# RMS norm in a two-layer decoder: sums of squares by a block of ones into one full bank, root and reciprocal in that bank

### Which function is being tuned?

```python
def rms_norm(x, g):
    xf = x.astype(jnp.float32)
    y = xf * lax.rsqrt(jnp.mean(xf * xf, axis=-1, keepdims=True) + RMS_EPS)
    return (y * g).astype(x.dtype)

for layer in range(2):
    h = rms_norm(x, norm_mix_g[layer])
    q, k, v, u, gates = split(h @ w_in[layer])          # 1024 -> 4096
    y_a = moba_attention(q, k, v) @ w_branch_a[layer]   # 8 heads of 64, block-sparse
    y_b = multiscale_pool(u, ...) @ w_branch_b[layer]
    g = sigmoid(gates)
    x = x + (g[0] * y_a + g[1] * y_b) @ w_out[layer]
    h = rms_norm(x, norm_ffn_g[layer])
    x = x + conv_gated_mlp(h, w_up[layer], ...)         # 2 x 2816, conv of 3, w_down
return rms_norm(x, norm_final_g)
```

### What was edited?

The column of ones becomes a block of 128x128 ones. It is the stationary operand of `stat` now, and a row of squares (128x512) the moving one: eight products sum the rows of a chunk into a whole bank, with the sum of a token in all 128 partitions. Bank 6 serves even chunks and bank 7 odd ones. `spread` and the `rstd` tiles are gone: ScalarE takes the root of the 128x512 bank in place, VectorE the reciprocal in place, and the scaling reads the bank. Between projections, `stat` of row m-2 of a chunk stands after the projection of row m, and rows 6 and 7 after row 0 of the next chunk; the scalings of chunk c-1 come two at a time behind the adds of rows 2 to 5. At the start, rows are summed as their squares are done.

```diff
@@ -282,12 +282,10 @@
         pv = per("pv", [128, NPV], F32)
         cb = per("cbs", [128, NCB], BF16)
         wpl = per("wpl", [128, L, 4, 128], BF16)
-        rstd = [per("rstd%d" % i, [128, 4], F32) for i in range(2)]
         ring = [per("ring%d" % i, [128, 8, 128], BF16) for i in range(RING)]
         ident = cb[:, CB_ID:CB_ID + 128]
         tri = cb[:, CB_TRI:CB_TRI + 128]
-        ones1 = cb[:, CB_ONE:CB_ONE + 1]
-        identf = pv[:, PV_ID:PV_ID + 128]
+        ones = cb[:, CB_ONE:CB_ONE + 128]
         lt = cb[:, CB_LT:CB_LT + 64].rearrange("p (n m) -> p n m", n=8)
 
         o = top[0]
@@ -438,26 +436,16 @@
                 pe.wait_ge("tile", key)
                 return ring[index[key] % RING]
 
-            def stat(n, c):
-                i = c % 2
-                claim(6, "root", n, c)
-                pe.wait_ge("cb")
-                pe.wait_ge("sq", n, c, 7)
-                for j in range(4):
-                    for kc in range(8):
-                        ins = t.matmul(bank(6, j, j + 1), sq[:, i, kc, j * 128:(j + 1) * 128], ones1,
-                                       start=(j == 0 and kc == 0), stop=(kc == 7), skip_group_check=True)
-                ins.then_inc(pe.sem, pe.mark("stat", n, c))
-
-            def spread(n, c):
-                i = c % 2
-                claim(7, "h", n, c, 7)
-                pe.wait_ge("pv")
-                pe.wait_ge("rstd", n, c)
-                for j in range(4):
-                    ins = t.matmul(bank(7, j * 128, (j + 1) * 128), rstd[i][:, j:j + 1].to_broadcast([128, 128]),
-                                   identf, start=True, stop=True)
-                ins.then_inc(pe.sem, pe.mark("spread", n, c))
+            def stat(n, c, *rows):
+
+                b = 6 + c % 2
+                for kc in rows:
+                    if kc == 0:
+                        claim(b, "h", n, c, 7)
+                    pe.wait_ge("cb")
+                    pe.wait_ge("sq", n, c, kc if n > 0 else kc // 2)
+                    t.matmul(bank(b), ones, sq[:, c % 2, kc, :], start=(kc == 0), stop=(kc == 7)).then_inc(
+                        pe.sem, pe.mark("stat", n, c, kc))
 
             def project(w, n, c, b, lo=0, hi=8):
                 pe.wait_ge("h", n, c, 7)
@@ -487,9 +475,7 @@
                         if c == 3:
                             used(l, kind, 0)
                     if l > 0 and c == 0:
-                        stat(n, 3)
-                    if l > 0 and c == 1:
-                        spread(n, 3)
+                        stat(n, 3, 6, 7)
                 for item in order:
                     kind = item[0]
                     if kind == "S":
@@ -618,10 +604,10 @@
                         used(l, kind, m)
 
             def between_norms(n, c, m):
-                if m == 1 and c > 0:
-                    stat(n, c - 1)
-                if m == 3 and c > 0:
-                    spread(n, c - 1)
+                if m >= 2:
+                    stat(n, c, m - 2)
+                if m == 0 and c > 0:
+                    stat(n, c - 1, 6, 7)
 
             def out_proj(l):
                 n = FFN[l]
@@ -667,11 +653,8 @@
                                     claim(4 * part + c, "tap", l, i, part, 1 if c else 0)
                                     ins = project(w, n, c, 4 * part + c)
                                 ins.then_inc(pe.sem, pe.mark("up", l, i, part, hf))
-                                if (i, hf) == (0, 0):
-                                    if part == 0:
-                                        stat(n, 3)
-                                    else:
-                                        spread(n, 3)
+                                if (i, hf, part) == (0, 0, 0):
+                                    stat(n, 3, 6, 7)
                                 if hf == 1:
                                     used(l, "up", col)
                     if p < 2:
...
                 gates(l)
                 out_proj(l)
                 ffn(l)
-            stat(LAST, 3)
-            spread(LAST, 3)
+            stat(LAST, 3, 6, 7)
 
         def scalar_program():
             a = act.e
 
             def root(n, c):
-                i = c % 2
                 act.wait_ge("pv")
-                act.wait_ge("stat", n, c)
-                if c >= 2:
-                    act.wait_ge("spread", n, c - 2)
-                a.activation(rstd[i][:, :], bank(6, 0, 4), AF.Sqrt, bias=pv[:, PV_EPS:PV_EPS + 1],
+                act.wait_ge("stat", n, c, 7)
+                a.activation(bank(6 + c % 2), bank(6 + c % 2), AF.Sqrt, bias=pv[:, PV_EPS:PV_EPS + 1],
                              scale=1.0 / D).then_inc(act.sem, act.mark("root", n, c))
 
             def square(n, c, kc):
                 i = c % 2
                 if c >= 2:
-                    act.wait_ge("stat", n, c - 2)
+                    act.wait_ge("stat", n, c - 2, 7)
                 act.wait_ge("add", n, c, kc)
                 a.activation(sq[:, i, kc, :], xs[:, c, kc, :], AF.Square).then_inc(
                     act.sem, act.mark("sq", n, c, kc))
@@ -775,8 +753,8 @@
                 for c in range(NCH):
                     for m in range(8):
                         square(n, c, m)
-                        if m == 1 and c > 0:
-                            root(n, c - 1)
+                    if c < 3:
+                        root(n, c)
 
             def ffn(l):
                 pb = l * PV_L
@@ -804,10 +782,10 @@
             for c in range(NCH):
                 for j in range(4):
                     if c >= 2:
-                        act.wait_ge("stat", 0, c - 2)
+                        act.wait_ge("stat", 0, c - 2, 7)
                     act.wait_ge("x", c, j)
                     a.activation(sq[:, c % 2, 2 * j:2 * j + 2, :], xs[:, c, 2 * j:2 * j + 2, :], AF.Square).then_inc(
-                        act.sem, act.mark("sq", 0, c, 2 * j + 1))
+                        act.sem, act.mark("sq", 0, c, j))
                 root(0, c)
             for l in range(L):
                 mixer(l)
@@ -820,14 +798,14 @@
             v = dve.e
 
             def invert(n, c):
-                i = c % 2
+                b = 6 + c % 2
                 dve.wait_ge("root", n, c)
-                v.reciprocal(rstd[i][:, :], rstd[i][:, :]).then_inc(dve.sem, dve.mark("rstd", n, c))
-
-            def scale_rows(n, c):
+                v.reciprocal(bank(b), bank(b)).then_inc(dve.sem, dve.mark("rstd", n, c))
+
+            def scale_rows(n, c, lo=0, hi=8):
                 dve.wait_ge("pv")
-                dve.wait_ge("spread", n, c)
-                for kc in range(8):
+                dve.wait_ge("rstd", n, c)
+                for kc in range(lo, hi):
                     out = hs[:, c, kc, :]
                     if n == LAST:
                         out = yst[c % 2][:, kc, :]
@@ -835,8 +813,9 @@
                             dve.wait_ge("y", c - 2, kc // 2)
                     if n > 0:
                         dve.wait_ge("add", n, c, kc)
-                    v.scalar_tensor_tensor(out, xs[:, c, kc, :], pv[:, GCOL[n] + kc:GCOL[n] + kc + 1], bank(7),
-                                           ALU.mult, ALU.mult).then_inc(dve.sem, dve.mark("h", n, c, kc))
+                    v.scalar_tensor_tensor(out, xs[:, c, kc, :], pv[:, GCOL[n] + kc:GCOL[n] + kc + 1],
+                                           bank(6 + c % 2), ALU.mult, ALU.mult).then_inc(
+                                               dve.sem, dve.mark("h", n, c, kc))
 
             def k_out(l, m, c, b):
                 dve.wait_ge("k other", l, m, c)
@@ -1024,8 +1003,8 @@
                             dve.sem, dve.mark("add", n, c, m))
                         if m == 1 and c > 0:
                             invert(n, c - 1)
-                        if m == 3 and c > 0:
-                            scale_rows(n, c - 1)
+                        if 2 <= m <= 5 and c > 0:
+                            scale_rows(n, c - 1, 2 * m - 4, 2 * m - 2)
 
...
-    cbm[:, CB_ONE:CB_ONE + 2] = 1.0
+    cbm[:, CB_ONE:CB_ONE + 128] = 1.0
```

More of the change, by code:

```diff
@@ L41 @@
 CB_ONE = 320
-NCB = 322
+NCB = 448
 RING = 10
@@ L687, in tensor_program @@
             for c in range(NCH):
-                stat(0, c)
-                spread(0, c)
+                stat(0, c, *range(8))
             for l in range(L):
```

### What does the profiler show before the change?

How to read it: one execution, slowest core, us unless ns; L and a number is a source line. 1 busy time by engine, 2 the same in 40 slices (tenths; PEclk the granted TensorE clock), 3 DMA queues, 4 the chain that set the end, 5 groups by cost and what they waited for, 6 DMA issues and landing times.

```text
span 2145.7 us, 31830 instructions; the slowest of 8 cores (2134.8 to 2145.7 us)
## 1 busy us (share of the span) xinstructions
PE 1904.5 (89%) x12288; PEld 945.7 (44%) x12288; DVE 1258.6 (59%) x1720; ACT 826.1 (39%) x995; POOL 125.1 (6%) x240
## 2 busy tenths in 40 slices
PE   1878878999999999999998887899999999999997
PEld 1644534444544444443455554444444434434444
DVE  2643554334678658658773544633456874874876
ACT  3366555222344124224436555622233430430443
POOL 1000000000000000000010000000001000000000
PEclk9999999999999999999999999999999999999998
DMA  9100100222122222222130010021203222213213
GB/s 221 18 14 2 31 11 11 34 41 45 28 40 33 39 35 31 38 40 27 19 57 11 6 26 11 11 35 30 45 15 55 35 33 36 38 27 45 32 18 157
DMA packets 38658, 79.56 MB, mean 37 GB/s; under 512 B 4320, under 2 KB 8544, under 8 KB 38496
## 3 DMA queue, kind: packets, MB, share of 16 engines
q0 software_dynamic: 33760, 60.39, 19.4%
q1 hardware_dynamic: 4752, 17.15, 2.4%
HBM read 129.51 MB, written 8.39 MB: 64 GB/s over the span
## 4 chain that ended last, share of the span: by engine, by line
PE 53%; DVE 23%; issue 12%; ACT 9%; DMA 2%; DVEq 0%; SPq 0%; ACTq 0%; POOL 0%; POOLq 0%
PE ps L465 18%; PE ps L651 13%; DVE tg L1059 10%; DVE tv L1059 6%; ACT tv L795 5%; PE ps L638 5%; PE ps L512 4%; PE ps L532 3%; PE ps L607 3%; PE ps L614 3%; ACT Pt L736 3%; PE ps L472 2%; DMA xs<-xt 2%; DVE hs L838 1%; PE ps L458 1%
## 5 line engine op out<-in xcount | busy, mean ns | idle before, releaser
L465 PE MATMUL ps<-hs,ring 128*128 128x512 bf16 x4608 | 1074.1, 384 | 70.3 <-DVE tv L1059 44.7
L465 PEld LDWEIGHTS ps<-hs,ring 128*128 128x128 bf16 x4608 | 446.0, 99 | 616.5 <-issue 119.3
L651 PE MATMUL ps<-hid,ring 128*128 128x512 bf16 x1408 | 308.8, 380 | 16.7 <-DVE hid L1038 15.1
L736 ACT ACTIVATE Pt<-ps 128x1024 bf16<-128x1024 f32 x320 | 277.6, 895 | 80.9 <-PE ps L512 47.5
L1059 DVE SCALAR_TENSOR_TENSOR tv<-ps,pv,tv 128x1024 f32<-128x1024 f32 (+2 forms) x176 | 225.8, 1283 | 119.0 <-ACT tv L795 109.8
L1059 DVE SCALAR_TENSOR_TENSOR tg<-ps,pv,tg 128x1024 f32<-128x1024 f32 (+2 forms) x176 | 225.0, 1279 | 32.5 <-ACT tg L795 23.4
L651 PEld LDWEIGHTS ps<-hid,ring 128*128 128x128 bf16 x1408 | 136.9, 98 | 183.4 <-issue 23.0
L801 ACT ACTIVATE tg<-tg 128x1024 f32<-128x1024 f32 x88 | 93.1, 1058 | 316.2 <-DVE tg L1059 316.1
L795 ACT ACTIVATE tg<-ps,pv 128x1024 f32<-128x1024 f32 x88 | 106.1, 1205 | 274.4 <-PE ps L465 270.7
L512 PE MATMUL ps<-qz,kz 72*128 72x512 bf16 (+3 forms) x640 | 184.1, 358 | 0.0
L532 PE MATMUL ps<-Vt,Pt 128*128 128x65 bf16 x2176 | 121.4, 196 | 55.9 <-ACT Pt L736 55.7
(11 more groups left out here) (82 smaller groups left out, 1303.3 us busy)
## 6 DMA issues: line engine op xcount, KB each, us to landing
ring<-w_up POOLq DMA_DIRECT2D x88, 256.0 KB, 3.8
ring<-w_in POOLq DMA_DIRECT2D x64, 256.0 KB, 4.4
xs<-xt SPq DMA_DIRECT2D x16, 512.0 KB, 28.1
yt<-yst SPq DMA_DIRECT2D x16, 512.0 KB, 2.7
ring<-w_down POOLq DMA_DIRECT2D x32, 224.0 KB, 3.7
ring<-w_ab POOLq DMA_DIRECT2D x16, 256.0 KB, 4.5
ring<-w_out POOLq DMA_DIRECT2D x16, 256.0 KB, 5.2
ring<-w_down POOLq DMA_DIRECT2D x16, 256.0 KB, 3.8
```

Of the source, the lines that this page charges most:

```text
L465: ins = t.matmul(bank(b), w[:, kc, :], hs[:, c, kc, :], start=(kc == 0), stop=(kc == 7))
L651: ins = t.matmul(bank(b), w[:, kc, :], hid[:, kc, chunk(c)], start=(kc == 0), stop=(kc == hi - lo - 1))
L736: a.activation(Pt[:, pi, 0:w], ps[:, sl * 1024:sl * 1024 + w], AF.Exp, scale=0.125).then_inc(act.sem, act.mark("E", l, s))
```

### How long did it take before?

| of the profile (core 3) | value |
|---|---|
| PE busy | 1904.5 us, 89% |
| VectorE (DVE) busy | 1258.6 us, 59% |
| ScalarE (ACT) busy | 826.1 us, 39% |
| chain that ended last | PE 53%, DVE 23%, issue 12%, ACT 9% |
| residual add, L1023, 128x512 | mean 684 ns, x128 |
| scaling, L838, 128x512 | mean 742 ns, x160 |
| square, L715, 128x512 | mean 630 ns, x128 |
| root, L707, 128x4 | mean 257 ns, x20 |
| sigmoid from a bank, L770, 128x512 | mean 598 ns, x64 |

### Faster or slower?

The edit cost 1.3% of the run time.

The changed kernel takes 2175.64 us (median of 2 runs, 2175.03 to 2176.24) against 2145.83 us, a ratio of 1.0134 with a 95% interval of 1.0109 to 1.0159: the medians are 29.8 us apart. The slowest core spans 2174.0 us, and the eight span 2161.8 to 2174.0 us at mean granted clocks of 0.977 to 0.984.

The account below looks back on a forecast made before the run. The prediction took TensorE to set the pace in most places, with VectorE taking over in the third down pass. Its terms, 4 + 6 + 1.5 - 3, gave about +8 us, hence 2154 us, range 2145 to 2170.

Parts of the forecast that it names:

- The price of the reciprocal: On VectorE, a reciprocal of 512 columns instead of 4 was estimated at 2.8 to 3.2 us, from 177 ns at 4 columns.
- TensorE neither gains nor loses: Between projections, removing narrow products and spreading saves 1.67 us per chunk; eight added products cost 1.73 us.
- The cycle of a chunk in the third down pass: VectorE's cycle of about 15.2 us exceeds TensorE's 13.8 us period, costing 1.4 us per chunk for three chunks.
- A gain of 2 us per third pass from earlier sums: In each of two third down passes, earlier sums give back 2 us of a loss of about 4 us.
- the end: At the kernel's end, a reciprocal takes the place of a spreading, costing +0.5 us.
- The output projection "just fits": In the output projection, VectorE's cycle of about 15.2 us just fits TensorE's period of 15.5 us.
- The up stage, 3 us in each layer: In the up projection, chunk 3's norm is exposed, so the longer reciprocal adds about 3 us in each layer.
- The start, a gain of 3 us: At the start, TensorE no longer waits behind the last spreading, begins about 5 us earlier and keeps perhaps 3.
- The projections of layer 1, +1 us: In the mixer of layer 1, the change costs perhaps +1 us.
- Slower by twice the price: Reciprocal costs 6 us, some 16 exposed chunks each pay 3 us more, about 2200 us; slower by over 2% 0.03.
- +8 us: Over the whole kernel, the forecast change in time: 4 + 6 + 1.5 - 3, about +8 us.

### Why was the prediction wrong?

**The main cause.** The prediction had 2154 us, 2145 to 2170, and the kernel took 2175.64; its chance of 0.96 went to a change within 2%, and that came true. The change makes VectorE take a reciprocal of 128x512 instead of 128x4, 3361 ns instead of 177, for each of 20 norm chunks. When a plain operation of 695 ns stood in its place and nothing else was altered, the kernel took 2146.04 us instead of 2175.64: all of the 29.8 us went with it. When the wide reciprocal alone was put into the kernel before, that kernel took 2207.63 us. The place of the sums is the second cause: with the reciprocal kept and the eight sums of a chunk put back together behind row 1 of the next chunk, two executions took 2161.58 and 2166.55 us, and the stages with a norm were 6.4 us shorter, so some 6 to 11 us hang on it as long as the reciprocal is wide. The prediction had the reciprocal's price nearly right. What failed is what it made of it: it set the loss of a third down pass at 2 us, of an output projection at nothing and of the start at a gain of 3, and the runs showed 7.7 and 8.5, 2.3 each, and a loss of 0.5.

**The price of the reciprocal: nearly right.** The prediction worked out 2.8 to 3.2 us from the 177 ns at 4 columns; it is 3.36. A copy of 512 columns takes 690 ns, so by width alone one would have written 0.7 us.

**TensorE neither gains nor loses: right to 0.2 us per chunk.** 32 narrow products and a spreading (1.67 us per chunk) gave way to eight products of 512 columns (1.73 us). With the plain operation for the reciprocal, the output projections of four chunks took 61.7 us against 61.1 before.

**The cycle of a chunk in the third down pass: right in kind, small in size.** The prediction had a cycle of 15.2 us on VectorE against 13.8 on TensorE. It is 15.66, which over three chunks makes 5.6 us instead of 4. That the sum came so near is in part luck: TensorE's product of the next row 1 (1.62 us), behind whose add the reciprocal waits, was not in it; the root's 0.8 us was in it and is not on the measured chain; and four adds with eight scalings took 7.64 us, not 8.7.

**A gain of 2 us per third pass from earlier sums: wrong in sign.** The sum of row 0 now stands behind the product of row 2 and needs the square of row 0. VectorE comes to that row's add only after it has finished the gated product of the stage before (at 1045.74 us), so TensorE waits 1.84 us; the first reciprocal of the pass begins 19.7 us after the pass's first product, where before it was 18.5, so later and not earlier. With the sums put back together behind row 1 of the next chunk it is 19.1 us, so row by row they bring the reciprocal no earlier, and the passes fell from 62.7 and 77.0 to 59.5 and 73.9 us: the place of the sums costs about 3 us per pass. The two third passes were forecast to lose 2 us each, and the end 0.5; the measured losses are 7.7 and 8.5 us, end included, and this is the largest miss. With the plain operation for the reciprocal, the same passes lose 1.8 and 0.1.

**The output projection "just fits": wrong.** The prediction put VectorE's cycle of 15.2 us against a period of 15.5 on TensorE, and so set the loss at nothing. The period is 15.87 us (reciprocals at 544.99, 560.86 and 576.73), and the stage lost 2.3 us in either layer; 1.6 of 2.3 go with the reciprocal. The chain of waits stays with TensorE there, so the two engines are nearly level. A fit within 2% of an estimated sum was no ground for zero.

**The up stage, 3 us in each layer: right.** TensorE waited 3.88 us for the scaling of chunk 3 before and 6.96 after; the stages lost 2.5 and 2.7 us. With the plain operation for the reciprocal they lose 0.6 and 0.8.

**The start, a gain of 3 us: wrong.** TensorE does begin 4.1 us earlier, since no spreading stands ahead of it. But VectorE empties the first banks only after the last reciprocal and eight scalings, and the first projections of layer 0 took 4.6 us longer. With the plain operation for the reciprocal the gain stays: they took 21.9 us instead of 26.9. The step that failed looked at TensorE's queue and not at VectorE's.

**The projections of layer 1, +1 us: too small.** They lost 4.3 us. The reciprocal stands in VectorE's order ahead of bank copies, and the scaling of chunk 3 ends later; on core 3, the worst one, TensorE waits 7.78 us, and its granted clock is 0.58 just after (last section). With the plain operation for the reciprocal 3.0 us of loss stay, and with the reciprocal kept and the sums put back together 1.8, so this place is not the reciprocal's alone; how the two work together here was not tried.

**Slower by twice the price: not what happened.** The way named for a loss over 2% was a reciprocal of 6 us. The loss came to 1.34% at 3.36 us, because the exposed places (the third passes, the output projections, the start and the projections of layer 1) were set at less than they cost.

In sum: +8 us were forecast (8.5 by its terms). Four terms were short, the third passes with the end by 11.7 us, the output projections by 4.6, the start by 3.5, the projections of layer 1 by 3.3, and the up stages came 0.8 below their term. That gives the 30.8 us by which the stages with a norm grew. That the slowest core's +29.8 us lies so near it is chance: the other stages were 5.2 us shorter in the profiled execution, and the slowest core lost more than the median one (+27.2 us).

### What carries over to other kernels?

Ask of every operation how its time grows with columns: the reciprocal of one value per token takes 0.18 us per chunk ahead of the broadcast over partitions and 3.36 us behind it, and the spreading that this saves took TensorE 0.89 us between projections. Where a norm is pipelined with projections, follow one chunk's value around all engines until it meets itself, and compare that cycle with the busiest engine's work; a sum of row r put close behind row r makes TensorE wait for the slow engine's first add (1.84 us here). An order that hides a long operation (here worth 32 us against the old order with the same wide reciprocal) can still lose to a short operation that needs no hiding.

### What did the runs show of the hardware?

The changed kernel has reciprocals of two sizes that read a bank, 128x512 (3361 ns) and, in the attention, 128x4 (179 ns). So one column costs (3361 - 179)/508 = 6.26 ns, six times the 1.04 ns of a copy, and the fixed part is about 154 ns, near the 157 ns of copies. In the kernel with the wide reciprocal alone it was 3367 ns. The Trainium skill, "VectorE: DVE Perf Modes", section "First, the fixed hardware budget", says that the reciprocal is an iterative divide on the engine's pipeline with a repeat count of 8. The trace shows six times the time per column of a copy; no run here shows that the repeat is the reason.

After the wait of 7.78 us in the projections of layer 1, this is the changed kernel, core 3, by windows: the stretch, its length, busy us of each engine with instructions, granted clock, DMA share and GB/s.

```profile
1104.00:1112.00 8.00, 8.00 (x63) 4.58 (x62) 1.94 (x3) 3.35 (x7) 0.00 (x0) 1.00 0.76 116
1119.90:1127.50 7.60, 0.00 (x0) 0.00 (x0) 7.47 (x13) 0.00 (x0) 0.00 (x0) 0.64 0.00 0
1127.60:1133.30 5.70, 5.70 (x16) 2.16 (x17) 2.42 (x4) 1.19 (x2) 0.55 (x1) 0.58 0.07 6
```

TensorE, at full clock (2.4 GHz) before the wait, was granted 0.64 of it during the wait and 0.58 in the 5.7 us after, most of them at 1.2 GHz; its 16 products took 5.94 us there and 3.62 us before the wait. At the same place of the kernel before, core 3 again, the wait was short and the products kept their speed:

```profile
1115.01 3.61 PE L465 MATMUL ps<-hs,ring 128*128 128x512 bf16 x16 [1.58 <-DVE hs L838]
```

So on this core a wait of VectorE's making cost about 2.3 us more than its own length. On core 1, with a wait of 5.11 us, the 16 products took 5.57 us.
